# Projections of an encoder layer: each float32 matmul replaced by three float32r matmuls on split operands

## What was changed

Every weight unit is split into a part `high`, copied into a float32r view (ScalarE for 11 units, VectorE for two), and a part `low`, the difference (GpSimd, in place). The turned tokens are split the same way into `h_high`, which lies in a chunk of `ring`, and `h_low`, in the place of hT. A product w h becomes high h_high + high h_low + low h_high, accumulated in the same bank. Each slot of `wbuf` now holds both parts, so there are three slots and no longer six. The names ending in _r are float32r views of the same memory.

```diff
--- before.py
+++ after.py
@@ -4,6 +4,7 @@
 from concourse import mybir
 
 F32 = mybir.dt.float32
+F32R = mybir.dt.float32r
 I32 = mybir.dt.int32
 U32 = mybir.dt.uint32
 ALU = mybir.AluOpType
@@ -68,7 +69,7 @@
 
     UNITS = [(n, h) for n, _, w in GROUPS for h in range(w // 256)]
     UI = {u: i for i, u in enumerate(UNITS)}
-    WBUF = 6
+    WBUF = 3
 
     with ExitStack() as ctx:
         def sb(name, shape, dt=F32):
@@ -81,8 +82,12 @@
 
 
 
+        with nc.sbuf_tensor("ring_r", [P, CHUNKS, CW], F32R) as ring_r, \
+                nc.sbuf_tensor("wbuf_r", [P, WBUF, 4096], F32R) as wbuf_r, \
+                nc.sbuf_tensor("hT_r", [P, KT, TOK], F32R) as hT_r:
+            pass
         ring = sb("ring", [P, CHUNKS, CW])
-        wbuf = sb("wbuf", [P, WBUF // 2, 4096])
+        wbuf = sb("wbuf", [P, WBUF, 4096])
         hT = sb("hT", [P, KT, TOK])
 
         half = ring[:, :, :].rearrange("p c (a n) -> p (c a) n", a=2)
@@ -124,8 +129,15 @@
         dlt = route[0:NE, 1536:1536 + 3 * NPASS].rearrange("p (i n) -> p i n", i=3)
 
 
+        h_high = ring_r[:, 2, :].rearrange("p (k n) -> p k n", k=KT)
+        h_low = hT_r
+
+        def w_part(u, which):
+
+            return wbuf_r[:, u % WBUF, which * 2048:(which + 1) * 2048]
+
         def w_raw(u):
-            return wbuf[:, u % WBUF // 2, u % 2 * 2048:(u % 2 + 1) * 2048]
+            return wbuf[:, u % WBUF, 0:2048]
 
         lnp = sb("lnp", [P, 2, D])
 
@@ -192,7 +204,7 @@
 
 
 
-        names = ("x_in0 x_in1 emb_in rows_in ln1_in ln2_in par_in "
+        names = ("x_in0 x_in1 emb_in rows_in high_act high_dve low_ready h_split ln1_in ln2_in par_in "
                  "wout_in bias_in zeroed consts h_ready lb_ps proj_done job_done logf_ready logf_in exps_in "
                  "k_ready var_ready std_ready zg_sig mx_ready prob_ready attn_cat rec_cat rms_std mix_half "
                  "pad_ready mix_done hT_params x1_ready logit_done top_ready g4_ready mask_ready gate_ready "
@@ -263,6 +275,14 @@
 
         def unit_is_done(eng, name, half=1):
             eng.wait_ge(s["proj_done"], UI[name, half if (name, 1) in UI else 0] + 1)
+
+        BY_DVE = (9, 10)
+
+        def high_is_ready(eng, u):
+            if u in BY_DVE:
+                eng.wait_ge(s["high_dve"], BY_DVE.index(u) + 1)
+            else:
+                eng.wait_ge(s["high_act"], u + 1 - sum(b < u for b in BY_DVE))
 
         def tiles_of(ap, c):
 
@@ -410,7 +430,11 @@
                    allow_small_or_imprecise_dtypes=True))
             const(g.memset(esel[:, :], 0.0))
             const(g.memset(putT[:, :], 0.0))
+            low, _, _, _ = counted(pool, s["low_ready"])
             padded, _, _, _ = counted(pool, s["pad_ready"])
+            for u in range(len(UNITS)):
+                high_is_ready(pool, u)
+                low(g.tensor_tensor(w_part(u, 0), w_raw(u), w_part(u, 1).bitcast(F32), ALU.subtract))
             for d in range(2):
                 job_is_done(pool, ("kpT", d, TT - 1))
                 for o in range(2):
@@ -448,6 +472,12 @@
             preload(ACT.Sqrt)
             for t in range(TT):
                 ln_std(0, t)
+            def high(u):
+
+                act.wait_ge(win_in[u % WBUF], 16 * (u // WBUF + 1))
+                a.copy(w_part(u, 1), w_raw(u)).then_inc(s["high_act"], 1)
+
+            high(0)
             act.wait_ge(s["hT_params"], 1)
             for t in range(TT):
 
@@ -455,11 +485,10 @@
                 for k in range(4):
                     ins = a.activation(hT[:, k, t * P:(t + 1) * P], job_bank(("hT", t, 0))[:, k * P:(k + 1) * P],
                                        ACT.Identity, bias=embT[:, 1, k:k + 1], scale=embT[:, 0, k:k + 1])
-                    if k < 3:
-                        tick(ins)
-                    if k == 2:
-                        settle()
-                read(ins, ("hT", t, 0))
+                    tick(ins)
+                settle()
+                read(a.copy(h_high[:, 0:4, t * P:(t + 1) * P], hT[:, 0:4, t * P:(t + 1) * P]), ("hT", t, 0))
+            high(1)
             preload(ACT.Exp)
             act.dma_start(sink[:, :], attn_sink[0].partition_broadcast(P)).then_inc(s["par_in"], 16)
             act.dma_start(normg[:, :], hgrn_norm_g[0].partition_broadcast(P)).then_inc(s["par_in"], 16)
@@ -519,13 +548,18 @@
                 unit_is_done(act, "zg")
                 a.activation(gz[:, t, :], proj_bank("zg", t)[:, :], ACT.Sigmoid).then_inc(s["zg_sig"], 1)
 
+            high(2)
             unit_is_done(act, "qa")
             q4 = qaT.rearrange("p j n -> p (j n)")
             tick(a.copy(tiles_of(q4, 0), pair("qa", 0)))
             a.copy(tiles_of(q4, 1), pair("qa", 1)).then_inc(proj_read[GI["qa"]], 1)
+            for u in (3, 4, 5, 6):
+                high(u)
             sig_gate(0)
+            high(7)
             log_gate(0)
             probs(0)
+            high(8)
             sig_gate(1)
             probs_turned(0)
             probs(1)
@@ -534,9 +568,11 @@
             probs(2)
             probs_turned(1)
             exps(1)
+            high(11)
             probs(3)
             probs_turned(2)
             k_turned(0)
+            high(12)
             k_turned(1)
             probs_turned(3)
             sig_out(0)
@@ -647,13 +683,18 @@
             for t in range(TT):
                 job_is_done(dve, ("hT", t, 1))
                 for k in range(4):
-                    ins = v.tensor_scalar(hT[:, 4 + k, t * P:(t + 1) * P], job_bank(("hT", t, 1))[:, k * P:(k + 1) * P],
-                                          embT[:, 0, 4 + k:5 + k], embT[:, 1, 4 + k:5 + k], ALU.mult, ALU.add)
-                    if k < 3:
-                        tick(ins)
-                    if k == 2:
-                        settle()
-                read(ins, ("hT", t, 1))
+                    tick(v.tensor_scalar(hT[:, 4 + k, t * P:(t + 1) * P], job_bank(("hT", t, 1))[:, k * P:(k + 1) * P],
+                                         embT[:, 0, 4 + k:5 + k], embT[:, 1, 4 + k:5 + k], ALU.mult, ALU.add))
+                settle()
+                tt = slice(t * P, (t + 1) * P)
+                read(v.tensor_copy(h_high[:, 4:8, tt], hT[:, 4:8, tt]), ("hT", t, 1))
+            for t in range(TT):
+                tt = slice(t * P, (t + 1) * P)
+                for i in range(2):
+                    k4 = slice(4 * i, 4 * i + 4)
+                    job_is_read(dve, ("hT", t, i))
+                    v.tensor_tensor(h_low[:, k4, tt], hT[:, k4, tt], h_high[:, k4, tt].bitcast(F32),
+                                    ALU.subtract).then_inc(s["h_split"], 1)
 
             link(v.tensor_tensor(lbs[:, :, :], lbt[:, :, 0, :], lbt[:, :, 1, :], ALU.max))
             v.tensor_tensor(lbe[:, :, :, :], lbt[:, :, :, :],
@@ -711,6 +752,7 @@
                                 ALU.subtract).then_inc(s["exps_in"], 1)
 
             def q_in():
+                high(10)
                 unit_is_done(dve, "qh")
                 tick(v.tensor_copy(tiles_of(qhT, 0), pair("qh", 0)))
                 tick(v.tensor_copy(tiles_of(qhT, 1), pair("qh", 1)))
@@ -796,11 +838,17 @@
                 read(ins, ("kv", d, i))
 
             dve.wait_ge(s["par_in"], 64)
+            def high(u):
+
+                dve.wait_ge(win_in[u % WBUF], 16 * (u // WBUF + 1))
+                v.tensor_copy(w_part(u, 1), w_raw(u)).then_inc(s["high_dve"], 1)
+
             gates(0)
             scores(0)
             rescaled(0)
             scores(1)
             gates(1)
+            high(9)
             mixed(0)
             scores(2)
             rescaled(1)
@@ -1043,15 +1091,22 @@
                     pe.wait_ge(s["lbm_ready"], 1)
                 if half == 0 and g >= 2:
                     pe.wait_ge(proj_read[g - 2], 1)
-                w = w_raw(u).rearrange("p (k n) -> p k n", k=KT)
-                pe.wait_ge(win_in[u % WBUF], 16 * (u // WBUF + 1))
+                w_low, w_high = (w_part(u, i).rearrange("p (k n) -> p k n", k=KT) for i in range(2))
 
                 def products(outs, columns=True):
 
-                    for k in range(KT):
-                        for out, wc, hc in outs:
-                            ops = (w[:, k, wc], hT[:, k, hc])
-                            ins = mm(out, *(ops if columns else ops[::-1]), start=(k == 0), stop=(k == KT - 1))
+                    for i, (wp, hp) in enumerate(((w_high, h_high), (w_high, h_low), (w_low, h_high))):
+                        if i == 0:
+                            high_is_ready(pe, u)
+                        elif i == 1 and u == 0:
+                            pe.wait_ge(s["h_split"], 2 * TT)
+                        elif i == 2:
+                            pe.wait_ge(s["low_ready"], u + 1)
+                        for k in range(KT):
+                            for out, wc, hc in outs:
+                                ops = (wp[:, k, wc], hp[:, k, hc])
+                                ins = mm(out, *(ops if columns else ops[::-1]), start=(i == 0 and k == 0),
```

(1 more changed line is left out.)

## What the kernel has to compute

```python
def hybrid_mixer(h, w_in, sink, lb, norm_g, w_out):
    proj = h @ w_in                      # (256, 1024) @ (1024, 3328)
    q_a, k_a, v_a, q_h, i_h, zf_fwd, zf_bwd, z_g = jnp.split(proj, IN_SPLITS, axis=-1)
    attn = windowed_gqa(q_a, k_a, v_a, sink)
    rec = hgrn2_bidirectional(q_h, i_h, zf_fwd, zf_bwd, z_g, lb, norm_g)
    return jnp.concatenate([attn, rec], axis=-1) @ w_out
...
h = layer_norm(x, emb_ln_g, emb_ln_b)
mix = hybrid_mixer(h, ...)
h = layer_norm(DEEPNORM_ALPHA * h + mix, ln1_g, ln1_b)
ffn = moe_ffn(h, ...)                    # top 4 of 32 experts, up 1024x2048, down 1024x1024
h = layer_norm(DEEPNORM_ALPHA * h + ffn, ln2_g, ln2_b)
```

## The kernel as it stood

| | |
|---|---|
| time, median of 3 | 1158.32 us (1158.3 to 1159.42) |
| the profiled execution | 1159.42 us, span 1157.7 us |
| PE busy | 1133.4 us (98%) |
| PEld busy | 490.3 us (42%) |
| DVE busy | 308.5 us (27%) |
| ACT busy | 191.9 us (17%) |
| POOL busy | 12.9 us (1%) |
| DMA | 426.83 MB, mean 369 GB/s |
| chain that ended last | PE 73%, DMA 13%, SPq 10% |

### Its profile

The page is one execution under the profiler, slowest core; times in us unless marked ns, Lnnn a source line. Parts: engine busy times, 40 slices in busy tenths (PEclk is TensorE's granted clock), DMA queues, the critical chain, the costliest instruction groups (busy, mean ns, idle before and its releaser), DMA issues.

```text
span 1157.7 us, 14604 instructions
## 1 busy us (share of the span) xinstructions
PE 1133.4 (98%) x5207; PEld 490.3 (42%) x5207; DVE 308.5 (27%) x772; ACT 191.9 (17%) x388; POOL 12.9 (1%) x29
## 2 busy tenths in 40 slices
PE   7999999999999999999999999999999999999996
PEld 6889856333333333333333333333333333333333
DVE  5256435222222222222222222222222222221104
ACT  2263212111111111111111111111111111111111
POOL 2000100000000000000000000000000000000000
PEclk8999999999999999999999999999999999999999
DMA  9522687997999999999999999999999999999992
GB/s 322 165 73 79 248 358 250 365 416 302 386 419 418 418 418 418 418 418 418 419 418 417 418 418 418 418 418 418 418 418 418 418 418 417 418 419 417 418 417 84
DMA packets 89635, 426.83 MB, mean 369 GB/s; under 512 B 7984, under 2 KB 21328, under 8 KB 56816
## 3 DMA queue, kind: packets, MB, share of 16 engines
q1 hardware_dynamic: 88080, 426.14, 91.4%
q10 hardware_dynamic: 1536, 0.43, 0.2%
HBM read 425.50 MB, written 1.05 MB: 368 GB/s over the span
## 4 chain that ended last, share of the span: by engine, by line
PE 73%; DMA 13%; SPq 10%; DVE 1%; issue 1%; ACT 0%; DVEq 0%; ACTq 0%
PE bank L1265 25%; PE bank L1320 15%; DMA ring<-in_w_up_dram 13%; SPq L295 10%; PE bank L1245 8%; PE bank L1054 8%; PE bank L1231 4%; PE bank L1275 3%; PE bank L1082 2%; PE bank L1239 1%; PE bank L1306 1%; PE bank L1171 1%; PE bank L1157 1%; PE bank L1300 0%; PE bank L1190 0%
## 5 line engine op out<-in xcount | busy, mean ns | idle before, releaser
L1265 PE MATMUL bank<-ring,wbuf 128*64 128x512 f32 x2032 | 451.2, 593 | 5.9 <-DMA ring<-in_w_up_dram 5.9
L1265 PEld LDWEIGHTS bank<-ring,wbuf 128*64 128x64 f32 x2032 | 143.8, 137 | 301.0 <-issue 273.4
L1320 PE MATMUL bank<-ring,wbuf 128*64 128x512 f32 x960 | 217.5, 595 | 0.0
L1245 PE MATMUL bank<-wbuf,putT 128*128 128x512 f32 x264 | 122.0, 605 | 0.9 <-DVE wbuf L984 0.9
L1320 PEld LDWEIGHTS bank<-ring,wbuf 128*64 128x64 f32 x960 | 66.7, 137 | 124.6 <-issue 124.4
L962 DVE TENSOR_SCALAR hT<-iota_s,hT 128x64 f32<-128x64 f32 x62 | 12.9, 251 | 387.1 <-PE bank L1265 387.1
L971 DVE TENSOR_SCALAR wbuf<-bank 128x256 f32<-128x256 f32 x64 | 26.9, 420 | 332.2 <-PE bank L1265 332.2
L591 ACT ACTIVATE wbuf<-wbuf 128x256 f32<-128x256 f32 x64 | 26.6, 416 | 502.1 <-DVE wbuf L971 502.1
L1245 PEld LDWEIGHTS bank<-wbuf,putT 128*128 128x128 f32 x264 | 47.5, 189 | 74.7 <-issue 74.7
L949 DVE TENSOR_TENSOR wbuf<-wbuf,bank 128x512 f32<-128x512 f32 x124 | 76.7, 680 | 0.0
L1054 PE MATMUL bank<-hT,wbuf 128*128 128x256 f32 x272 | 62.2, 391 | 2.4 <-ACT hT L456 2.4
(11 more groups left out here) (232 smaller groups left out, 579.9 us busy)
## 6 DMA issues: line engine op xcount, KB each, us to landing
ring<-in_w_up_dram SPq DMA_DIRECT2D x254, 1024.0 KB, 19.0
ring<-in_w_down_dram SPq DMA_DIRECT2D x120, 1024.0 KB, 20.4
wbuf<-in_w_in_dram SPq DMA_DIRECT2D x13, 1024.0 KB, 7.2
wbuf<-in_w_out_dram SPq DMA_DIRECT2D x2, 2048.0 KB, 7.8
wbuf<-in_w_down_dram SPq DMA_DIRECT2D x4, 1024.0 KB, 6.0
mixa<-in_w_up_dram SPq DMA_DIRECT2D x2, 1024.0 KB, 14.6
mixa<-in_w_down_dram SPq DMA_DIRECT2D x2, 1024.0 KB, 8.9
cat<-in_w_down_dram SPq DMA_DIRECT2D x2, 1024.0 KB, 11.0
```

Of the source, the lines that this page charges most:

```text
L1245: mm(bank[4 + q][:, :], putT[:, (q // 2) * P:(q // 2 + 1) * P], ysb[:, (q % 2) * 512:(q % 2 + 1) * 512], start=start, stop=stop).then_inc( ...
L1265: ins = mm(bank[n][c * SLOTS:(c + 1) * SLOTS, :], xT[:, k, :], wk[:, c * FF + n * 512:c * FF + (n + 1) * 512], start=(k == 0), stop=(k == ...
L1320: ins = mm(bank[2 + n][c * SLOTS:(c + 1) * SLOTS, :], actT[:, i * P + c * SLOTS:i * P + (c + 1) * SLOTS], wk[:, c * D + n * 512:c * D + (n ...
```

## Measured

Run time went up by 0.65%.

The changed kernel took 1166.7 us (median of 7, 1162.2 to 1171.3) against 1158.3 us (7 runs): 1.0065 times the time before, 95% interval 1.0045 to 1.0087. It is slower, by 8.4 us.

A forecast was written before the change was run, and what follows sets the result against it. TensorE was taken as the bound around the change. A gain of 24 us, less 2 for copies and 4 for VectorE's waits and contention, left 18 us off 1158.3, so 1140 us, range 1131 to 1156.

The forecast's parts named there:

- TensorE is the bound in the projections, and the start of the experts reaches the end nearly whole: Projections, 92 to 94 us in all, follow one another on TensorE without waits; an earlier expert start arrives nearly whole.
- A float32r product of 256 columns is one record of 108 ns, for a gain of 24 us, 94 less 70: Projections: three float32r products make 325 ns instead of 432, 5.2 us a unit, 70 us in all, 24 us less.
- Copies ahead of the first product, 2 us: Before the first projection product: ScalarE's first copy and the copies of hT give back about 2 us.
- Subtractions lie beside TensorE, 2 to 4 us each, and VectorE's waits and its contention with GpSimd cost 4 us: Projections: 13 roundings and 13 subtractions fit inside 5.2 us a unit; VectorE's waits and contention give back another 4 us.
- Three slots for weights were feared: Projections: only three buffers hold weights, so a shorter stage shows some VectorE waits, within the 4 us given back.
- A slower kernel was put down to a second pass or unhidden weight loads, at about 1205 us: Projections: three products cost 650 ns instead of 432, adding about 47 us; chance of slower 0.13.

## Review

### Why the prediction was wrong: GpSimd's subtractions stop VectorE

The main cause: the changed kernel took 1166.7 us, and without GpSimd's 13 subtractions, with the same number and size of products on TensorE, 1148.2 us. The subtractions cost 18.5 us and turn a gain of about 10 us into a loss of 8.4. They do it by stopping VectorE. Each holds it for up to its whole 4.5 us as soon as VectorE comes to a copy, a rounding or a scalar operation from SBUF to SBUF, or to an instruction with two inputs in SBUF. Rounding 128x512 took 4.17 and 4.57 us beside a subtraction and 0.43 us without; a copy of 128x16 took 3.44 us and 0.18 without; four scalar operations of 128x256 took 3.34 us and 1.39 without; a product of 128x1024 took 5.63 us where its like took 1.22. TensorE waited for these results.

The Trainium skill, "SBUF — State Buffer", section "Who interferes with whom", says that the one of VectorE and GpSimd that comes first gets the ports they share for its whole instruction while the other fully blocks, that this touches VectorE's two-port copies, casts and scalar operations and its instructions with two SBUF inputs, and that ScalarE waits for nobody. The traces agree: the stopped roundings end 0.28 and 0.30 us behind the subtraction, a reduction with one SBUF input keeps its 1.22 us beside one, and ScalarE's roundings of 128x2048 take 1.88 to 1.92 us everywhere. The Trainium skill, "GPSIMD Engine Reference", section "3.1 Elementwise — side-by-side cycle accounting", gives 4497 ns for a float32 tensor_tensor of 2048 elements; here 4494 ns was the shortest and 4583 the median of 13.

Step by step:

- TensorE is the bound in the projections, and the start of the experts reaches the end nearly whole: right. The first expert product moved from 191.43 to 197.32 us, by 5.9, and the span from 1157.7 to 1163.5, by 5.8. Without the subtractions it started at 180.85 us, 10.6 earlier than in the kernel before, and the span was 11.2 shorter.
- A float32r product of 256 columns is one record of 108 ns, for a gain of 24 us, 94 less 70: one record is right, the gain was half of it, 12.8 us. The 94 were rounded up: 12 x 6.91 + 9.8 = 92.7 us, so the gain by its own figures was 22.5. Three errors add up to the rest. A record takes 120 ns (5.75 us for 48), so twelve units save 12 x (6.91 - 5.75) = 13.9 us. The kv unit, of which 16 products are only 128 columns wide, was taken to become cheaper and becomes dearer: one such float32 product took two records, 223 ns, and three float32r products take 332, so the unit goes from 7.0 to 8.2 us at the full clock. And the first five units of the kernel before (37.41 us, called five and a half, but they are four full ones and the kv unit) lost 2.7 us to the lower clock, which counted as a price of products; the changed kernel's first products lost 2.6 in the same way. TensorE's weight loads are busy 19.79 of 20 us from 80 to 100 us, and a record of half the columns takes 110 ns and not half of 120; both point to the weight loads as what bounds the rate, and no run tested it.
- Copies ahead of the first product, 2 us: right as far as they go. Without subtractions it started at 15.81 us against 13.86. What was missed is that GpSimd starts its first subtraction at 11.19 us, among them, and the start went to 22.12 us. With the first subtraction put behind the splitting of h the product started at 15.97 us, and the kernel took 1159.3 us: 7.4 us for this collision alone by the medians, 5.2 by the spans of the profiled executions.
- Subtractions lie beside TensorE, 2 to 4 us each, and VectorE's waits and its contention with GpSimd cost 4 us: this is the step that failed, and it decides the sign. Where 4 us stood for it the runs showed 18.5. They took 4.5 to 5.6 us each. That fits inside the 5.75 us of a unit, and TensorE waited for none of them; but the price was not their length, it was what they did to VectorE, which was the next bound (busy 16.73 of 20 us from 80 to 100 us in the kernel before). From 105.8 to 110.45 us TensorE waited 4.7 us for VectorE to read attention scores, which it could do only behind its stopped instructions. With the first collision taken away, 11.1 us (1159.3 - 1148.2) were still lost to the later ones.
- Three slots for weights were feared: without subtractions they cost nothing measurable. With three slots and float32 products the kernel took 1159.0 us, ratio 1.0004 (0.9994 to 1.0013). With float32r products and no subtraction it took 1148.2 us with three slots and 1147.8 with six. Beside the subtractions they may cost something: in the changed kernel a load (50.42 us, 5.04 long) and its rounding stand in the chain ahead of VectorE's stopped work, and no run with subtractions had more slots.
- A slower kernel was put down to a second pass or unhidden weight loads, at about 1205 us. Neither came: three products cost 360 ns and not 650. The kernel became slower by a way that the prediction held to be a detail.

Without the contention the forecast would have been a gain of 22 us, and without the subtractions 10 were measured. That this lies inside the range given, 1131 to 1156 us, is the width of the range and not a right price of the products.

TensorE's first units in the kernel before and the kv unit's 128-column products (3.57 us to the next start), then the same products in float32r, from the version with six slots (48 records, 5.31 us to the next start):

```profile
13.86 20.02 PE L1054 MATMUL bank<-hT,wbuf 128*128 128x256 f32 x80 [2.40 <-ACT hT L456]
33.72 3.73 PE L1054 MATMUL bank<-wbuf,hT 128*128 128x128 f32 x32
```

```profile
31.93 5.48 PE L1090 MATMUL bank<-wbuf_r,hT_r 128*128 128x128 f32 x48
```

At the full clock 80 records take 17.3 us (216 ns each, 6.91 us by 32), and here they took 19.9 (13.86 to 33.72).

The sum at the end of the last unit of products, before to after: products -12.8, later start +8.3, TensorE's waits +6.4 (4.7 and 1.7), turnings at the lower clock +1.5 (twelve of them behind the wait of 4.7 us took 1.12 and 1.71 us where the same take 0.44 and 0.87 at the full clock). The first products lost about the same to the lower clock in both, 2.6 us, and add nothing. That is +3.4 of the measured 131.93 - 127.68 = 4.25 us; 0.8 us is not accounted for. Without the subtractions the sum closes: products -12.8, start +1.95 (15.81 for 13.86 us), the first products at the lower clock +0.2 (3.0 us lost for 2.7, by the chain), together 10.6 us, and the last unit ended at 117.10 for 127.68 us, 10.6 earlier. Another 1.6 us came later, in the router, where the granted clock was 0.50 from 182 to 184 us; in the same part of the kernel before it was 1.00. TensorE had waited the same 0.82 us for ScalarE ahead of it in both. The low clock came at this place with the first subtraction put later too (0.50 from 178 to 180 us), and not without subtractions (1.00 throughout); what lowered it is open.

### What to carry to other kernels

Before work goes to an idle GpSimd, count what VectorE does beside it: every copy, rounding or scalar operation from SBUF to SBUF and every instruction with two SBUF inputs may stand for the length of GpSimd's instruction, so the price is VectorE's delay on the path and not GpSimd's busy time. Cutting GpSimd's instruction into pieces frees VectorE and lengthens GpSimd's own work: here eight pieces gave 5.5 of the 18.5 us back and made GpSimd the one that was waited for, and one wait that kept its first instruction out of a short critical stretch gave back 7.4 (the intervals of the two runs overlap, so which of them is better is open). And a product with fewer passes is priced from a measured record and not from its columns: three cheap products in place of one dear one saved 17% of a unit and not 25%, and with 128 columns they cost 49% more than the one.

### What was not expected of the hardware

- A float32r product of 256 columns took 120 ns a record; one of 128 columns about 110 ns (5.3 us for 48), hardly less.
- The hold goes both ways: a subtraction of 256 elements took 0.74 us undisturbed and 1.06 to 1.8 beside VectorE in the chain of that run, 2.68 at the longest; one of 2048 took 4.49 to 5.56 us.
- The changed kernel spread over 9 us (1162.2 to 1171.3) where the kernel before spread over 1.7. Its mean granted clock went with it: 0.989 in the run of 1162.17 us, 0.985 in that of 1171.34. Without the subtractions the four runs lay within 1.4 us.
